# The last attention head, the first output-projection blocks and the feed-forward rounds of an encoder layer

### What is the reference?

```python
def hybrid_layer(x, mem, ...):
    ...
    mla_out = mla_attention(...)                      # 8 heads of 64 values, softmax over 8192 keys
    mixed = jnp.concatenate([rms_norm(lru_out, lru_out_norm), rms_norm(mla_out, mla_out_norm)], axis=-1)
    x = x + mixed @ w_out                             # 1024 x 1024
    x = x + memory_cross_attention(rms_norm(x, mem_attn_norm), ...)   # 4 heads, 256 memory tokens
    gu = rms_norm(x, ffn_norm) @ w_up                 # 1024 x 5632
    gu = depthwise_conv(gu, ffn_conv_w, ffn_conv_b, FFN_CONV // 2, FFN_CONV // 2)
    g, u = gu[..., :D_FF], gu[..., D_FF:]             # D_FF = 2816 = 22 tiles of 128
    return x + (jax.nn.silu(g) * u) @ w_down
```

### What does the change do?

- The barrier between stages b and d is gone; waits on single semaphores take its place. Buffers that are written in the overlap lie in other memory, and the first block has its own buffers for squares and for the second norm's factor.
- The order of blocks is 0, 1, 4, 2, 3 instead of 4, 0, 1, 2, 3. Blocks 0 and 1 hold columns that the second pass of head 7 doesn't write. Their "on" norms, and the projection of block 0 in two halves ("ca", then "c"), are put between the last 32 steps of that pass.
- After the last step, the norm of block 0 and the projection of block 1 are put beside the last output's copy and division. That division takes its reciprocal on ScalarE (Ln, then Exp with scale -1) instead of four VectorE reciprocals.
- In stage d the projection tiles of a block come one turn of the loop earlier, and the loop has one turn fewer.
- The feed-forward rounds have 4, 4, 4, 5 and 5 channel tiles instead of 5, 5, 5, 5 and 2.

The bodies of stage d's loops become functions (`pe_d`, `act_d`, `dve_d`, `pool_on_sq`) that both step lists call. Core of the diff:

```diff
...
-        SQO3 = bf(4 * NMAX).rearrange("p (c t) -> p c t", c=4)
         XSQ = bf(8 * NMAX).rearrange("p (k t) -> p k t", k=8)
-        DR1, DRO, DRQ, DRD = (f32(NMAX) for _ in range(4))
+        DR1, DRQ, DRD = (f32(NMAX) for _ in range(3))
         DSQ = bf(NMAX)
         DQM = [bf(NMAX) for _ in range(2)]
         DPT = [bf(NMAX) for _ in range(4)]
         OMT = [[bf(NMAX) for _ in range(4)] for _ in range(2)]
         DR2 = f32(NMAX)
 
+        regs[:] = [[vv_o, vv_o + NKT * 64]]
+        SQO3 = bf(4 * NMAX).rearrange("p (c t) -> p c t", c=4)
+        XSQ0 = bf(8 * NMAX).rearrange("p (k t) -> p k t", k=8)
+        DRO, DR10 = f32(NMAX), f32(NMAX)
...
-        ROUNDS = [5, 5, 5, 5, 2]
+        ROUNDS = [4, 4, 4, 5, 5]
...
+        BO = [0, 1, 4, 2, 3]
...
-                t = 3
+                t, t0 = 3, NKT * (NP - 1) + 32
...
+                assert t + 4 < t0
+                for t, what, i in ((0, "on_sq", 0), (6, "on", 0), (7, "on_sq", 1), (8, "on_w", 0), (14, "on", 1), (16, "on_w", 1)):
+                    at.setdefault(t0 + t, []).append((what, BO[i], 0))
+                for j in range(16):
+                    at.setdefault(t0 + 9 + 22 * j // 16, []).append((("ca", "c")[j % 2], BO[0], j // 2))
...
-            for c in range(4):
-                yield ("rec", 7, Q, c)
+            yield ("x1sq", BO[0], 0)
+            yield ("rec", 7, Q, "all")
+            yield from tiles("c", 1, 0, 2)
             yield ("mul", 7, Q)
+            yield ("on_sq", BO[2], 0)
+            yield ("x1sq", BO[0], 1)
+            yield from tiles("c", 1, 2, 4)
+            yield ("x1", BO[0], 0)
+            yield from tiles("c", 1, 4, 8)
+            yield ("h1", BO[0], 0)
+            yield ("on", BO[2], 0)
+            yield ("h1", BO[0], 1)
...
-        BO = [4, 0, 1, 2, 3] if NBK == 5 else [NBK - 1] + list(range(NBK - 1))
...
-            yield from tiles("on_sq", 0, 0, 1)
-            yield from tiles("on", 0, 0, 1)
-            yield from tiles("on_sq", 1, 0, 1)
-            yield from tiles("on", 1, 0, 1)
-            yield from tiles("on_w", 0, 0, 1)
-            for i in range(NBK + 3):
+            for i in range(1, NBK + 3):
                 yield from tiles("on_w", i + 1, 0, 1)
                 yield from tiles("on_sq", i + 2, 0, 1)
-                yield from head_slot(i - 1, 0, tiles("c", i, 0, 2), tiles("c", i, 2, 4) + tiles("x2sq", i - 3, 1, 2) + tiles("x2", i - 3, 0, 1))
+                yield from head_slot(i - 1, 0, tiles("c", i + 1, 0, 2), tiles("c", i + 1, 2, 4) + tiles("x2sq", i - 3, 1, 2) + tiles("x2", i - 3, 0, 1))
                 yield from tiles("hn", i - 3, 0, 1)
-                yield from head_slot(i - 1, 1, tiles("c", i, 4, 6), tiles("c", i, 6, 8))
+                yield from head_slot(i - 1, 1, tiles("c", i + 1, 4, 6), tiles("c", i + 1, 6, 8))
...
-            sp.drain().then_inc(stage_end.s, 1)
...
-            sp.wait_ge(stage_end.s, 5 * 2)
+            sp.wait_ge(pv.s, pv.at(NT_ALL - 1))
+            sp.wait_ge(side.s, side.at("hv", 8))
...
+        def pool_on_sq(pool, b):
+            q0, n = qblocks[b]
+            i = BO.index(b)
+            if i == 0:
+                pool.wait_ge(o_mul.s, o_mul.at(8 * NP - 2))
+                pool.wait_ge(side.s, side.at("hv", 8))
+            elif i == 2:
+                pool.wait_ge(o_mul.s, o_mul.at(8 * NP - 1))
+            if i:
+                pool.wait_ge(on_ss.s, on_ss.at(BO[i - 1]))
+            pool.tensor_tensor(out=SQO3[:, :, 0:n], in0=ON3[:, :, q0:q0 + n], in1=ON3[:, :, q0:q0 + n], op=ALU.mult).then_inc(
+                on_sq.s, on_sq.tick(b))
...
             pe_stage_b(pe)
-            end_of_stage(pe, 2)
...
+            if what == "ca" or what in BANKED and (what, b) != ("c", BO[0]):
+                ring_free(pe, step)
+            if what == "on":
+                if i == 0:
+                    pe.wait_ge(side.s, side.at("hv", 8))
...
+            elif what in ("ca", "c"):
+                if k == 0 and (what == "ca" or i):
+                    pe.wait_ge(on_done.s, on_done.at(b))
+                    if i == 0:
+                        pe.wait_ge(wol_in.s, wol_in.at("w"))
+                        pe.wait_ge(wom_in.s, wom_in.at("w"))
+                d = slice(k * 128, (k + 1) * 128)
+                if what == "ca" or i:
                     for c in range(4):
                         pe.matmul(ring(step)[:, 0:n], lhsT=WOL3[:, c, d], rhs=MIXL3[:, c, q0:q0 + n], start=(c == 0), stop=False)
+                if what == "c":
                     for c in range(4):
                         ins = pe.matmul(ring(step)[:, 0:n], lhsT=WOM3[:, c, d], rhs=ON3[:, c, q0:q0 + n], start=False, stop=(c == 3))
                     ins.then_inc(c_mm.s, c_mm.tick(b, k))
...
+                elif what == "rec" and step[3] == "all":
+                    Q = step[2]
+                    act.wait_ge(acc_out.s, acc_out.at(Q, 1))
+                    act.activation(out=RB[0:64], in_=OC[64:128], func=AF.Ln).then_inc(a_rec.s, a_rec.tick(Q, "ln"))
+                    act.wait_ge(a_rec.s, a_rec.at(Q, "ln"))
+                    act.activation(out=RB[0:64], in_=RB[0:64], func=AF.Exp, scale=-1.0).then_inc(a_rec.s, a_rec.tick(Q, "all"))
+                elif what in D_KINDS:
+                    act_d(act, step)
...
             dve_stage_b(dve)
-            end_of_stage(dve, 2)
...
-                elif what == "rec":
+                elif what == "rec" and step[3] != "all":
...
-                    dve.wait_ge(o_rec.s, o_rec.at(Q, 3))
+                    dve.wait_ge(*((a_rec.s, a_rec.at(Q, "all")) if Q == 8 * NP - 1 else (o_rec.s, o_rec.at(Q, 3))))
...
```

More of the change, by code:

```diff
@@ L365, in _write @@
             sig(n) for n in ("bk_mm", "bk_sq", "bk_ss", "rk", "bv_mm", "bq_mm", "bq_w", "bq_ss", "bq_rb"))
-        id_w, q_root, q_in = (sig(n) for n in ("id_w", "q_root", "q_in"))
+        id_w, q_root, q_in, a_rec = (sig(n) for n in ("id_w", "q_root", "q_in", "a_rec"))
         wkt_in, ident, h_mm, hs_ex, hd_w = (sig(n) for n in ("wkt_in", "ident", "h_mm", "hs_ex", "hd_w"))
@@ L440, in _write @@
         a_tiles = []
+        BO = [0, 1, 4, 2, 3]
+        assert NBK == 5
         NP = CH // 1024
@@ L509, in prologue_steps, with tiles @@
             yield ("rk", 0)
+        def tiles(what, j, lo, hi):
+            return [(what, BO[j], k) for k in range(lo, hi)] if 0 <= j < NBK else []
         def attention_steps():
@@ L612, in _write @@
         ring_no, ring_key = {}, []
-        for step in d_steps():
+        D_KINDS = ("on_sq", "on", "on_w", "ca", "c", "x1sq", "x1", "h1")
+        for step in list(attention_steps()) + list(d_steps()):
             if step[0] in BANKED:
@@ L618, in ring @@
         def ring(step):
-            return ps[6 + ring_no[step] % 2]
+            return ps[6 + ring_no[("c",) + step[1:] if step[0] == "ca" else step] % 2]
         def ring_free(e, step):
+            step = ("c",) + step[1:] if step[0] == "ca" else step
             if ring_no[step] >= 2:
@@ L754, in pool_program @@
                         pool.dma_start(out=WMH3, in_=w_mkv[:, 512:1024].rearrange("(k p) c -> p k c", p=128)).then_inc(wmv_in.s, wmv_in.tick16("w"))
[L755 to L760, removed]
+                elif what == "hw":
+                    pool_d_weights(pool)
+                elif what == "on_sq":
+                    pool_on_sq(pool, step[1])
             for step in d_steps():
                 if step[0] == "on_sq":
[L764 to L770, removed]
+                    pool_on_sq(pool, step[1])
             for r in range(NR):
@@ L787, in pool_program, with pool_d_weights @@
                     pool.dma_start(out=WDN[r % 2][jj], in_=w_dn[(j0 + jj) * 128:(j0 + jj + 1) * 128, :]).then_inc(wd.s, wd.tick16(r, jj))
+        def pool_d_weights(pool):
+            pool.wait_ge(h_mm.s, h_mm.at("s", 1))
+            pool.dma_start(out=WOL3, in_=w_out[0:512, :].rearrange("(c p) d -> p c d", p=128)).then_inc(wol_in.s, wol_in.tick16("w"))
+            pool.dma_start(out=WOM3, in_=w_out[512:1024, :].rearrange("(h p) d -> p h d", p=128)).then_inc(wom_in.s, wom_in.tick16("w"))
+            pool.dma_start(out=WMQ3, in_=w_mq.rearrange("(k p) c -> p k c", p=128)).then_inc(wmq_in.s, wmq_in.tick16("w"))
+            pool.dma_start(out=WMO3, in_=w_mo.rearrange("(h p) d -> p h d", p=128)).then_inc(wmo_in.s, wmo_in.tick16("w"))
+        def pool_on_sq(pool, b):
[10 more added lines that the diff above has]
+                on_sq.s, on_sq.tick(b))
         def pool_stage_a(pool):
@@ L1154, in pe_stage_b, with pe_d @@
                     ins.then_inc(m_mm.s, m_mm.tick("v", step[2]))
+                elif what in D_KINDS:
+                    pe_d(pe, step)
         def pe_stage_d(pe):
             for step in d_steps():
[L1158 to L1174, removed]
+                pe_d(pe, step)
+        def pe_d(pe, step):
+            what, b, k = step
+            q0, n = qblocks[b]
+            i = BO.index(b)
+            if what == "ca" or what in BANKED and (what, b) != ("c", BO[0]):
```

(150 more changed lines are left out.)

96 lines of the change are left out of this document (3 added, 93 removed).

### Where does the old version spend its time?

How to read it: one execution, slowest core, us unless ns; L and a number is a source line. 1 busy time by engine, 2 the same in 40 slices (tenths; PEclk the granted TensorE clock), 3 DMA queues, 4 the chain that set the end, 5 groups by cost and what they waited for, 6 DMA issues and landing times.

```text
span 2620.4 us, 38690 instructions; the slowest of 8 cores (2610.7 to 2620.4 us)
## 1 busy us (share of the span) xinstructions
PE 2129.6 (81%) x10777; PEld 929.4 (35%) x10777; DVE 1686.7 (64%) x2874; ACT 1938.0 (74%) x2321; POOL 468.9 (18%) x408
## 2 busy tenths in 40 slices
PE   3656556662269999999999999999688699999985
PEld 1222222220134343434343434353244345555542
DVE  2898989999755454545454545431356489898975
ACT  3778778898569999999999999989455455444420
POOL 4333333553200202020202020200100011011000
PEclk9877777875569999999999999999889899999998
DMA  6322232220200021000001000023100334233206
GB/s 141 49 37 40 41 46 33 37 33 5 34 13 8 7 27 33 8 11 8 11 8 11 8 11 7 11 65 55 52 1 1 32 45 53 25 45 37 25 9 129
DMA packets 110091, 81.83 MB, mean 31 GB/s; under 512 B 62208, under 2 KB 102656, under 8 KB 109888
## 3 DMA queue, kind: packets, MB, share of 16 engines
q0 software_dynamic: 83056, 46.67, 14.1%
q1 hardware_dynamic: 26832, 32.68, 6.3%
HBM read 117.54 MB, written 8.46 MB: 48 GB/s over the span
## 4 chain that ended last, share of the span: by engine, by line
PE 49%; ACT 17%; DVE 17%; issue 12%; DMA 2%; POOL 1%; DVEq 1%; ACTq 0%; SPq 0%; POOLq 0%
PE psum L1038 13%; ACT arena L1455 12%; PE psum L1050 11%; PE psum L1244 7%; PE psum L1258 4%; PE psum L904 3%; DVE arena L1654 3%; DVE arena L1777 3%; DVE arena L2089 2%; DMA arena<-w_in 2%; PE psum L1195 1%; PE psum L919 1%; PE psum L1176 1%; PE psum L1178 1%; DVE arena L2073 1%
## 5 line engine op out<-in xcount | busy, mean ns | idle before, releaser
L1455 ACT ACTIVATE arena<-psum,arena 128x1024 bf16<-128x1024 f32 x1024 | 1058.1, 1114 | 33.7 <-PE psum L1038 24.1
L1038 PE MATMUL psum<-arena 128*128 128x512 bf16 x2048 | 612.4, 380 | 14.2 <-ACT arena L1455 7.8
L1050 PE MATMUL psum<-arena 128*128 128x512 bf16 x2048 | 608.0, 379 | 1.3 <-ACT arena L1455 0.4
L1549 ACT ACTIVATE arena<-psum,arena 128x410 f32<-128x410 f32 (+1 forms) x220 | 150.3, 695 | 258.7 <-PE psum L1244 219.0
L1244 PE MATMUL psum<-arena 128*128 128x412 bf16 (+1 forms) x1760 | 323.9, 337 | 5.5 <-DVE arena L2089 2.0
L2089 DVE SCALAR_TENSOR_TENSOR arena<-psum,arena 128x410 f32<-128x410 f32 (+1 forms) x440 | 274.7, 643 | 46.5 <-ACT arena L1549 23.0
L1050 PEld LDWEIGHTS psum<-arena 128*128 128x128 bf16 x2048 | 199.4, 97 | 248.6 <-issue 10.7
L904 PE MATMUL psum<-arena 128*128 128x512 bf16 (+1 forms) x1008 | 249.5, 407 | 19.3 <-DVE arena L1625 13.8
L1038 PEld LDWEIGHTS psum<-arena 128*128 128x128 bf16 x2048 | 143.6, 97 | 285.3 <-issue 267.3
L1244 PEld LDWEIGHTS psum<-arena 128*128 128x128 bf16 x1760 | 169.0, 97 | 147.7 <-issue 16.1
L919 PE MATMUL psum<-arena 128*128 128x512 bf16 (+2 forms) x176 | 65.1, 476 | 166.7 <-ACT arena L1333 133.2
(11 more groups left out here) (247 smaller groups left out, 2777.3 us busy)
## 6 DMA issues: line engine op xcount, KB each, us to landing
arena<-xt POOLq DMA_DIRECT2D x20, 1024.0 KB, 10.2
arena<-w_up POOLq DMA_DIRECT2D x44, 256.0 KB, 5.2
arena<-roots SPq DMA_DIRECT2D x35, 205.0 KB, 4.3
arena<-xt SPq DMA_DIRECT2D x4, 1640.0 KB, 10.0
out<-arena SPq DMA_DIRECT2D x16, 410.0 KB, 15.9
arena<-w_down POOLq DMA_DIRECT2D x22, 256.0 KB, 10.5
arena<-w_in SPq DMA_DIRECT2D x1, 3072.0 KB, 21.4
arena<-w_in SPq DMA_DIRECT2D x1, 2048.0 KB, 14.3
```

What stands on the lines that cost most here:

```text
L1038: ins = pe.matmul(ps[2 * (i % 2) + half], lhsT=kt[:, t * 128:(t + 1) * 128], rhs=qt[:, q0 + 512 * half:q0 + 512 * (half + 1)], start=True, ...
L1050: ins = pe.matmul(ps[4 + half], lhsT=vv3[:, t, :], rhs=PT[i % 4][:, 512 * half:512 * (half + 1)], start=(t == 0), stop=(t == NKT - 1))
L1455: act.activation(out=PT[i % 4], in_=psum[:, b:b + 1024], func=AF.Exp, scale=RK[h][:, i % NKT:i % NKT + 1]).then_inc(ex.s, ex.tick(i))
L1549: act.activation(out=c_[:, 0:n], in_=ps[(2 * it + s) % 5][:, 1:n + 1], func=AF.Identity, scale=PP[:, fwo + 3 * chn + 1:fwo + 3 * chn + 2], ...
```

### What were the times without the change?

| | |
|---|---|
| time before, median of 3 | 2627.56 us (2627.08 to 2630.32) |
| the profiled execution, its own time | 2621.96 us |
| its span, slowest core | 2620.4 us |
| PE busy | 2129.6 us (81%) |
| ACT busy | 1938.0 us (74%) |
| DVE busy | 1686.7 us (64%) |
| POOL busy | 468.9 us (18%) |
| mean granted clock, all cores | 0.900 to 0.907 |

### What did the forecast say?

ScalarE's exps were taken to pace the end of attention, then a serial chain, with TensorE nearly full in stage d. Savings of 19 + 8 + 19 = 46 us, less 2 us for seams, gave 2584 us, range 2569 to 2600.

### Did it help?

The kernel now needs 1.4% less time.

| | before | after |
|---|---|---|
| median of all four runs | 2628.94 us | 2591.14 us |
| three of the four runs | 2627.08 to 2630.32 us | 2588.91 to 2591.31 us |
| span of the profiled execution, slowest core | 2620.4 us | 2589.3 us |
| PE busy | 2129.6 us | 2125.4 us |
| ACT busy | 1938.0 us | 1940.4 us |

The ratio of after to before is 0.9857, with a 95% interval of 0.9839 to 0.9874.

A forecast was written before the change was run, and what follows sets the result against it.

The forecast's parts named there:

- the overlap of attention with the next stage: End of attention and stage d: net 19 us saved at the end of attention, 8 us in stage d.
- the feed-forward rounds: Feed-forward stage: 21 us moved beneath the stores, 4 us given back, 2 us of idle time regained; 19 us saved.
- seams: Whole change: 2 us taken off the 46 us sum of savings.
- the mechanism forecast: Last feed-forward round: three matmuls for each of 40 tiles, 21 us, move from before the stores to beneath them.
- some 11 us of idle time: TensorE between 2500 and 2595 us, feed-forward stage: idle for some 11 us, of which 2 us were counted back.
- VectorE's limit: Feed-forward rounds of four come closer to it; turning VectorE-bound was part of the slower case, 2640 us, slower chance 0.02.
- a slower start of the stores: End of the feed-forward stage: 4 us given back from the 21 us moved beneath the stores.
- From the last exp to the first memory head: Serial chain after attention: 48 us shrink to about 20 us, saving 28 us.
- The last pass of attention: Beside 22 steps, 16 projection pieces add 11 us of TensorE work; TensorE needs 30 us against 22, growing 8 us.
- the norms: Last pass of attention: their small ScalarE work adds 1 us.
- The memory-head stage: Stage d: one turn loses its projection, 11 us of TensorE work where TensorE is nearly full; 8 us saved.

The follow-up runs named there:

- the overlap alone: The changed kernel with the feed-forward rounds put back to 5, 5, 5, 5, 2; ratio to the kernel before 0.9962, four runs of 2614.4 to 2616.9 us.

### Why was the prediction right, and where it was off?

The prediction was 2584 us with a range of 2569 to 2600; the kernel takes 2591 us, 37 us less than before instead of 44. The direction and the range held. That the sum came within 7 us is in part luck, as two misses of opposite sign met in it: the overlap of attention with the next stage gave 10 us where 27 were forecast, and the feed-forward rounds gave 27 us where 19 were (2 us of the forecast went to seams).

**The main cause, worth 27 of the 34 us on core 2: the last feed-forward round has five channel tiles instead of two.** With the rounds changed alone, the kernel before took 2595 to 2600 us instead of 2624 to 2627, and the feed-forward stage 487.0 instead of 517.0 us (core 2). On core 0 the last up-projection started 467 us after the first before and 438 us with the new rounds. Of these 29 us,
- 21 us are the mechanism forecast: three matmuls of 0.17 us for each of 40 down-projection tiles moved from ahead of the last up-projection to behind it, where the stores of the output run anyway. A last round of four instead of five, the first round being the same, made the stage 7.1 us longer, against the 6.9 us of one matmul for each of 40 tiles; 5.4 us of it lay ahead of the last up-projection.
- 2.5 us are the smaller first round (with rounds of 5, 4, 4, 4 and 5 tiles it was 440.6 instead of 438.1 us).
- The remaining 5 to 6 us go with TensorE's idle time in the old last round. The prediction counted 2 of some 11 us of idle time back, since rounds of four bring VectorE closer to its limit; this term was too small. The step list gives VectorE the up-projection's work ahead of the additions, and with only 10 ups for 40 down tiles TensorE ran into additions not done: it waited 10.4 us for VectorE in that round and what follows it, and 1.0 to 3.1 us in the last round of ups with the new sizes; over the whole stage it was 13.5 and 7.8 us. A wait of 3.8 us at that round's start was also followed by a fall of the granted clock, to 0.50 in a window of four microseconds on core 0. The exact share of each in the 5 to 6 us stays open. VectorE's limit didn't bite: TensorE is busy 102.8 of 104 us in the last full round of the changed kernel.

The prediction gave back 4 us for a slower start of the stores. Measured, the stretch from the last up-projection to the end went from 51.2 to 52.2 us on core 2, so 1 us; with the rounds changed alone it was 48.9 us there. It differs by up to 6 us between the cores of one run, so no more can be said than that the 21 us of matmuls added little to it.

**From the last exp to the first memory head: right, 2 us too good.** Forecast was that the 48 us between the end of the last exp and the first memory head shrink to about 20; they went from 48.2 to 21.9 us on core 2. The reason given, that VectorE has the additions of block 1 ahead of the normed block, is what the chain of waits shows on core 5: the last of these tiles end on TensorE at 1886.3 us, then the normed block takes VectorE until 1894.2 us, and the memory head starts at 1894.5 us.

**The last pass of attention: right mechanism, term too small.** The forecast was that 16 pieces of block 0's projection, put between the last steps of attention, cost 8 us beyond what the exps leave free, and the norms 1 us. The pass grew by 13.1 us on core 2 (13.9 on core 0), its last 32 steps by 13.9 (45.1 instead of 31.2 us). Most of this is the pieces' own part, and it is as forecast: the exps are up to 1.56 us apart instead of 1.0, and the last 20 gaps between them, with 14 pieces in them, take 27.9 us instead of 20.1. By the rates of the chain, the pieces are 8 us of the 13.9 (16 of 0.69 us, less 0.14 us of slack in 22 steps). The norms are about 2 us, not 1: the first holds ScalarE for 1.2 us (0.61 + 0.55) between two exps, and the second puts four matmuls of 0.70 us in all on a TensorE that is full. The other 4 us no term of the forecast held. They lie at the end of the first norm: TensorE waited 2.0 us for the normalised block, which the first piece needs, and then ran for four microseconds at a granted clock of 0.61, which cost another 1.9 us. With the projection pieces put behind the last exp, the pass took 1096.6 us on core 0, 2 us above before, the stretch behind it grew by 10.7 us, and the memory-head stage was 2.6 us shorter. So hiding this projection beneath the exps gained nothing, and with the projection behind the exps the three stretches together were 3.4 us shorter, as TensorE had only 0.14 us a step to spare. What gains is the rest of the overlap: even with the block's projection put behind the exps, from the start of the last exp to the memory head it was 33.8 us instead of 48.2 on core 0. The norms taken forward, the missing barrier, the reciprocal on ScalarE and the projection of block 1 in the gaps of the serial chain share in it; none of them was tested by itself.

**The memory-head stage: this step failed.** I counted 8 us for the turn of the loop that loses its projection, as TensorE was busy for 19.6 of 20 us there. The stage became 3.1 us longer on core 2, so the step is off by 11 us. The 20 us window was not the turn, in which TensorE was busy for 32.7 of 36.2 us on core 0; and the time that the remaining work takes did not stay the same: on core 0, the turn without its 64 projection matmuls took 35.2 instead of 36.2 us, its granted clock 0.85 instead of 0.96, and in the next turn the same 70 matmuls took 28.4 us at a clock of 0.71 instead of 24.4 us at 0.86. The chain matmuls of a memory head take 2.7 to 2.9 us for eight at the lower level (1.2 GHz) and 1.4 us at the upper one (2.4 GHz), and in the chain of waits of the turn that lost its projection, after the change, on core 5, four such groups of a memory head or a norm took 2.5 to 2.9 us each. With the same work the turn's length goes with the clock: 37.5 us at 0.77 on core 5, 35.2 us at 0.85 on core 0, and 33.6 us at 0.89 on core 0 with block 0's projection put behind attention. That the clock has the larger part in the miss was shown by adding work: with 64 unused matmuls in the two turns, 11 us of TensorE time, the turns took 33.4 and 23.0 us at clocks of 0.95 and 1.00, the stage 196.5 instead of 203.4 us, and the kernel 2583 instead of 2591 us. So about 7 us of the miss are the clock. The other 4 to 5 us were never there to gain: with the clock back, the stage is 3 us shorter than in the kernel before (199.6 us), not 8, since the turn is then bound by the chain of short steps through ScalarE, VectorE and TensorE. The Trainium skill, page "TensorE: Matmul & The Clock Gate", Part 1, says that "the default state is throttled, and activity releases the throttle"; by the windows just given, this case agrees.

By the ratios the rounds alone gave 29 us and the overlap alone 10, against 37 to 38 for both; the intervals, of 4 us and more either way, are wider than this difference.

### What carries over to other kernels?

When rounds are pipelined so that the last one's consumer stands alone over the output's stores, choose the split by what lies beneath the stores: here 21 us of matmuls moved there lengthened the end by about 1 us, since the stores still ended last. A thin last round also leaves the round before it with too few producer steps to hide in. Before moving matmuls beneath a ScalarE-paced loop, take the slack per step (here 0.14 us) times the steps; beyond it they cost what they cost anywhere. And don't expect a stage of short dependent matmuls to shorten by the work taken out of its gaps: price it by its chain of waits, and look at the granted clock of the stretch, as with emptier gaps the same chain can run slower (here groups of eight matmuls took 2.5 to 2.9 us instead of 1.4).

### What was not expected of the hardware?

Adding matmuls made the kernel faster. 64 matmuls whose result nobody uses, in the gaps of two turns, took 6.9 us off the memory-head stage on core 0 (203.4 to 196.5 us). And a fall of the clock stood behind a short wait: a small norm and a wait of 2.0 us for VectorE in the middle of dense attention were followed by a window of four microseconds at a granted clock of 0.61, which cost about 1.9 us (1.18 + 0.85 + 0.85 + 1.21 us for what took 0.69 + 0.43 + 0.43 + 0.69 us right after).
